# The low part of the first weight chunk in four pieces, its products between the others

### What does this kernel compute?

```python
def rmsnorm(x, g):
    return x * lax.rsqrt(jnp.mean(x * x, axis=-1, keepdims=True) + EPS) * g

xn = rmsnorm(h, norm_mix[l])                 # 512 tokens x 1024
proj = xn @ w_in[l]                          # q, keys and values of three branches, u, v, gates
q, kvc, kvs, kvw, uv, g_raw = jnp.split(proj, SPLITS, axis=-1)
k_cmp = compress(kvc[:, :, 0], ...)          # compressed blocks
o_nsa = nsa_attention(q, k_cmp, v_cmp, ...)
...                                          # spatial gating, merge, cross-attention, SwiGLU, final norm
```

### Which lines change?

VectorE makes the low part of chunk 0 in four pieces of 512 columns, each ahead of the low part of x of the same k-tile; three count on a new semaphore, the fourth on the old one. The low part of chunk 1 is made behind that of x's k-tile 4, ahead of those of k-tiles 5 to 7. On TensorE the four products with the low part of chunk 0 stand behind the high products of each k-tile; chunk 1's stand where they stood.

```diff
--- before.py
+++ after.py
@@ -274,7 +274,7 @@
         last_loaded = [sem(f"last_loaded{m}") for m in range(LAST_FEW)]
         first_loaded = [sem(f"first_loaded{u}") for u in range(4)]
         chunk_used = sem("chunk_used")
-        first_hi, hi_ready, lo_ready = sem("first_hi"), sem("hi_ready"), sem("lo_ready")
+        first_hi, hi_ready, first_lo, lo_ready = sem("first_hi"), sem("hi_ready"), sem("first_lo"), sem("lo_ready")
         zeros_ready = sem("zeros_ready")
         xhi_ready, xlo_ready, memhi_ready = sem("xhi_ready"), sem("xlo_ready"), sem("memhi_ready")
         xsq_ready, xsum_ready = sem("xsq_ready"), sem("xsum_ready")
@@ -644,13 +644,20 @@
                 dve.tensor_tensor(low(i)[:, :], raw(i)[:, :], hi(i).bitcast(F32), ALU.subtract).then_inc(lo_ready, 1)
 
             for k in range(KT):
+                if k < 4:
+                    cols = slice(k * T, (k + 1) * T)
+                    if k < 3:
+                        dve.wait_ge(first_hi, k + 1)
+                    else:
+                        dve.wait_ge(hi_ready, 1)
+                    dve.tensor_tensor(slots[SLOT[0]][1][:, cols], raw(0)[:, cols], WH[:, 0, cols].bitcast(F32),
+                                      ALU.subtract).then_inc(first_lo if k < 3 else lo_ready, 1)
                 dve.wait_ge(xhi_ready, k + 1)
                 dve.wait_ge(xsq_ready, k + 1)
                 dve.scalar_tensor_tensor(XL[:, k, :], XRAW[:, k, :], GMIX[:, k:k + 1], XH[:, k, :].bitcast(F32), ALU.mult,
                                          ALU.subtract).then_inc(xlo_ready, 1)
                 if k == 4:
-                    lower(0)
-            lower(1)
+                    lower(1)
             dve.wait_ge(xsq_ready, KT)
             step(dve.tensor_tensor(XSQ[:, 0:4, :], XSQ[:, 0:4, :], XSQ[:, 4:8, :], ALU.add))
             step(dve.tensor_tensor(XSQ[:, 0:2, :], XSQ[:, 0:2, :], XSQ[:, 2:4, :], ALU.add))
@@ -976,17 +983,26 @@
                     pe.wait_ge(xhi_ready, k + 1)
                     for j in range(4):
                         pe.matmul(dst[j][:, :], w[:, u * T + j * P:u * T + (j + 1) * P], XH[:, k, :], start=k == 0, stop=False)
+                    if half == 0:
+                        if u < 3:
+                            pe.wait_ge(first_lo, u + 1)
+                        else:
+                            pe.wait_ge(lo_ready, 1)
+                        for j in range(4):
+                            pe.matmul(dst[j][:, :], low(i)[:, u * T + j * P:u * T + (j + 1) * P], XH[:, k, :], start=False,
+                                      stop=False)
                     for v in [u - 1] * (u > 0) + [u] * (u == 3):
                         pe.wait_ge(xlo_ready, 4 * half + v + 1)
                         for j in range(4):
-                            pe.matmul(dst[j][:, :], w[:, v * T + j * P:v * T + (j + 1) * P], XL[:, 4 * half + v, :], start=False,
-                                      stop=False)
-                w = low_of(i)
-                for u in range(4):
-                    k = 4 * half + u
-                    for j in range(4):
-                        ins = pe.matmul(dst[j][:, :], w[:, u * T + j * P:u * T + (j + 1) * P], XH[:, k, :], start=False,
-                                        stop=k == KT - 1)
+                            ins = pe.matmul(dst[j][:, :], w[:, v * T + j * P:v * T + (j + 1) * P], XL[:, 4 * half + v, :],
+                                            start=False, stop=False)
+                if half == 1:
+                    w = low_of(i)
+                    for u in range(4):
+                        k = 4 * half + u
+                        for j in range(4):
+                            ins = pe.matmul(dst[j][:, :], w[:, u * T + j * P:u * T + (j + 1) * P], XH[:, k, :], start=False,
+                                            stop=k == KT - 1)
                 ins.then_inc(chunk_used, 1)
 
             pe.wait_ge(xsum_ready, 2)
```

### What did one profiled run look like?

The page is one execution under the profiler, slowest core; times in us unless marked ns, Lnnn a source line. Parts: engine busy times, 40 slices in busy tenths (PEclk is TensorE's granted clock), DMA queues, the critical chain, the costliest instruction groups (busy, mean ns, idle before and its releaser), DMA issues.

```text
span 243.8 us, 3216 instructions; the slowest of 8 cores (239.3 to 243.8 us)
## 1 busy us (share of the span) xinstructions
PE 231.6 (95%) x1316; PEld 129.0 (53%) x1316; DVE 77.6 (32%) x169; ACT 70.1 (29%) x134; POOL 10.4 (4%) x24
## 2 busy tenths in 40 slices
PE   8779999999999999999979999889999999999992
PEld 8648889955643444557636977633323323533320
DVE  1266953500527659563092231020101101100001
ACT  5677201062153557344421312220110110120002
POOL 2000404000000101000000000000000000000000
PEclk9988889988898999999998888999888888889989
DMA  5999999999999999999999999579999999999971
GB/s 147 305 333 330 341 341 337 321 343 337 323 325 354 335 339 336 335 313 345 336 343 351 335 348 331 203 226 327 300 335 328 352 335 347 331 347 339 295 278 43
DMA packets 12516, 76.58 MB, mean 314 GB/s; under 512 B 1363, under 2 KB 1620, under 8 KB 4054
## 3 DMA queue, kind: packets, MB, share of 16 engines
q1 hardware_dynamic: 12358, 76.25, 94.0%
q10 hardware_dynamic: 144, 0.13, 0.2%
HBM read 76.12 MB, written 0.26 MB: 313 GB/s over the span
## 4 chain that ended last, share of the span: by engine, by line
PE 59%; issue 30%; DMA 4%; DVE 2%; SPq 1%; ACT 1%; POOL 1%; POOLq 0%; DVEq 0%; ACTq 0%
PE lin L933 20%; DMA x_raw<-xT 4%; PE lin L1032 3%; PE lin L1057 3%; PE heads L1216 3%; PE score L1057 2%; PE score L1216 2%; PE lin L1011 2%; PE score L1076 2%; PE turn L1084 2%; PE score L988 2%; PE lin L1046 2%; PE heads L1095 2%; PE turn L988 2%; PE turn L946 1%
## 5 line engine op out<-in xcount | busy, mean ns | idle before, releaser
L933 PE MATMUL lin<-w_raw,h_turned 128*64 128x512 f32 (+1 forms) x224 | 49.8, 602 | 0.2 <-issue 0.2
L933 PEld LDWEIGHTS lin<-w_raw,h_turned 128*64 128x64 f32 x224 | 17.0, 150 | 27.6 <-issue 25.4
L933 PE MATMUL lin<-w_raw,xc 128*64 128x512 f32 x96 | 24.7, 651 | 0.0
L933 PE MATMUL lin<-w_raw,hidden 128*64 128x512 f32 x72 | 17.6, 641 | 0.0
L881 DVE SCALAR_TENSOR_TENSOR ffn_tanh<-ffn_tanh,turn 128x256 f32<-128x256 f32 (+1 forms) x6 | 2.4, 400 | 43.7 <-ACT ffn_tanh L614 43.7
L644 DVE TENSOR_TENSOR w_lo<-w_raw,w_hi 128x2048 fp32r<-128x2048 f32 x7 | 16.0, 2286 | 0.9 <-ACT w_hi L458 0.9
L448 ACT ACTIVATE tok<-lin,rq 128x512 f32<-128x512 f32 (+1 forms) x7 | 4.4, 628 | 36.3 <-PE lin L933 28.3
L458 ACT ACTIVATE w_hi<-w_raw 128x2048 fp32r<-128x2048 f32 x6 | 11.5, 1911 | 7.8 <-PE lin L1057 5.7
L933 PEld LDWEIGHTS lin<-w_raw,xc 128*64 128x64 f32 x96 | 6.4, 146 | 10.9 <-issue 10.9
L933 PEld LDWEIGHTS lin<-w_raw,hidden 128*64 128x64 f32 x72 | 5.3, 145 | 11.3 <-issue 10.2
L649 DVE SCALAR_TENSOR_TENSOR x_lo<-x_raw,x_hi 128x512 fp32r<-128x512 f32 x8 | 6.0, 752 | 14.2 <-ACT x_sq L468 14.2
(11 more groups left out here) (245 smaller groups left out, 388.0 us busy)
## 6 DMA issues: line engine op xcount, KB each, us to landing
w_raw<-wst SPq DMA_DIRECT2D x65, 1024.0 KB, 16.1
w_raw<-wst SPq DMA_DIRECT2D x4, 512.0 KB, 25.5
w_raw<-w SPq DMA_DIRECT2D x4, 256.0 KB, 6.3
x_raw<-xT SPq DMA_DIRECT2D x2, 512.0 KB, 10.6
mem_raw<-memT SPq DMA_DIRECT2D x1, 1024.0 KB, 9.9
cst<-cst SPq DMA_DIRECT2D x1, 848.0 KB, 17.4
x_raw<-xT SPq DMA_DIRECT2D x3, 256.0 KB, 6.0
xc<-xcT SPq DMA_DIRECT2D x1, 512.0 KB, 15.3
```

Source lines behind the costliest of these rows:

```text
L933: ins = pe.matmul(dst[s * OWN:(s + 1) * OWN, 0:width], x, w[:, (2 * u + s) * width:(2 * u + s + 1) * width], start=first and u == 0, stop= ...
```

### What were the times without the change?

| what | value |
|---|---|
| time, median of 3 runs | 245.35 us (244.15 to 245.58) |
| the profiled execution's own time | 245.56 us |
| its span on the slowest core (core 3) | 243.8 us |
| spans of the eight cores | 239.3 to 243.8 us |
| mean granted TensorE clock, core 3 | 0.903 |
| TensorE (PE) busy | 231.6 us, 95% |
| VectorE (DVE) busy | 77.6 us, 32% |
| ScalarE (ACT) busy | 70.1 us, 29% |
| moved by DMA | 76.58 MB, mean 314 GB/s |
| DMA engines' busy share, 6 to 152 us | 0.9 or more in every slice of 6.1 us |
| the same, 160 to 170 us | 0.89 |
| granted clock, 18 to 36 us | 0.81 |

### What was expected?

TensorE bounds the first 36 us, the transfers the end. Keys-stage waits of 0.9 + 0.3 + 1.8 = 3.0 us go, less 0.3 us for clock or late transfers: 2.7 us, giving 242.6 us, range 241.0 to 244.8.

### What happened to the run time?

The edit saved 0.6% of the run time.

| | before | changed |
|---|---|---|
| time, median of 14 runs each | 245.52 us (244.15 to 246.67) | 243.85 us (242.13 to 244.74) |
| ratio, with 95% interval | | 0.994 (0.992 to 0.996), 1.0 to 2.0 us, some 1.5 us |
| the profiled execution's own time | 245.56 us | 243.08 us |
| span of the slowest core | 243.8 us (core 3) | 241.3 us (core 0) |
| spans of the other seven | 239.3 to 243.2 us | 237.8 to 240.9 us |

The ratio leaves out executions in which one die ran over 1% longer than the other at a lower clock; the medians of all 14 differ by 1.7 us.

The account below looks back on a forecast made before the run.

Parts of the forecast that it names:

- VectorE's one operation of 2.29 us: Keys stage: TensorE waits 1.79 us for chunk 0's low part; four pieces of 0.6 to 0.7 us end that wait.
- the low products of k-tile 0: Keys stage: four products, about 1 us, fill some 0.9 us of TensorE's 1.29 us wait for k-tile 1's high part.
- The sum of 3.0 us in the keys stage: TensorE's waits for k-tile 1, k-tile 3 and chunk 0's low part shrink by 0.9 + 0.3 + 1.8 us.
- The term of 0.3 us for k-tile 3: Keys stage: with more work in hand, TensorE's 0.32 us wait for the high part of k-tile 3 goes.
- chunk 1 would start at about 19 us: Keys stage: the second chunk starts there instead of at 22.27 us; its high part, ready at 18.2 us, is just in time.
- the end follows the transfers: End of kernel: transfers run at full share nearly throughout and the last chunks are waited for, 1.9 us.
- 3.2 us of idle transfers: From 150 to 160 us transfers lacked a free slot; slots freed 3 us earlier let the gain pass to the end.
- The 0.3 us taken off for clock and late transfers: Deduction from the 3.0 us for denser work losing granted clock or transfers landing too late in between, leaving 2.7 us.
- The way to a slower kernel: Denser TensorE work lowers the clock, weights come late, the gain is given back: 246.0 us; chance of over 1% slower 0.05.

### Why the time fell by 1.5 us and not by 2.7

Forecast were 242.6 us, 2.7 us less than before; measured were 243.85 us, 1.5 us less by the ratio of 0.994 and 1.7 us by the medians. That lies in the stated range, 241.0 to 244.8 us, but not in the likelier class: a gain of over 1% had been given 0.50, one within 1%, which came, 0.45.

The main cause of what was measured: VectorE made the low part of chunk 0 early and in pieces, and the 2.1 to 2.4 us for which TensorE's products had stood idle in the keys stage went to 0.1 us or less (means of cores 0 to 3 and of 4 to 7). Two things took part of that back.

- The granted clock. From 12 to 36 us it was 0.88, 0.88, 0.93 and 0.93 on cores 4 to 7 before and 0.83 on all four changed, and the start of the sums behind the keys stage moved by 1.5 us there (34.6 to 33.1 us); on cores 0 to 3, with 0.82 to 0.87 before and 0.83 changed, it moved by 2.4 us (35.3 to 32.9).
- The stream of weights, on cores 4 to 7. Their 1.7 us at the cross-attention came down to 0.1 us at the end, while their products' waits for weights grew from 3.1 to 4.2 us per core. With 9.75 MB less to transfer the same four cores, at an equal granted clock (0.943 and 0.945), did not wait for weights and ended 3.2 us sooner, and 2.4 us sooner by the means over all executions at that clock.

Cores 0 to 3, mean 242.3 to 240.6 us, waited for weights 0.8 us per core before and 0.2 us changed, so the stream took nothing back there. Cores 2 and 3, whose mean clock was 0.903 before and 0.901 and 0.900 changed, ended 2.3 and 4.0 us sooner; cores 0 and 1, whose clock fell from 0.911 and 0.917 to 0.905 and 0.899, ended 0.6 us sooner and 0.1 us later. Over the 14 executions of the changed kernel the mean span of cores 0 to 3 follows their mean clock: 239.2 to 239.8 us in the four at 0.909, 240.2 to 241.9 us in the ten at 0.896 to 0.905; that of cores 4 to 7 shows no such order. The time is the slowest core's, and after the change all eight ended near one another, at 237.8 to 241.3 us, some held by the stream and some by TensorE at its granted clock. Whether the lower clock of cores 0 and 1 came of the change isn't shown; in the pair with fewer transfers the mean clock of cores 0 to 3 went the other way, from 0.924 to 0.937.

Point by point.

- That VectorE's one operation of 2.29 us, started late, held TensorE back, and that four pieces would end this wait: right. The pieces take 0.69 us each, and with VectorE's part of the change alone, TensorE in its old order and at full clock, the sums started about 2 us sooner (at 31.3 to 31.6 us in place of 33.4). The Trainium skill, "Perfetto Trace Analysis", section "Optimizing Scalar/DVE Operations", says that where ScalarE or VectorE has time to spare but holds others up, smaller instructions may let the work be done sooner. The trace agrees: VectorE is busy for 32% of the span, and the split costs it 4 x 0.69 - 2.29 = 0.5 us that nobody waits for.
- That the low products of k-tile 0 would fill some 0.9 us of a wait of 1.29 us: right in kind. On cores where that wait was 0.9 or 0 us they could fill no more than that.
- The sum of 3.0 us in the keys stage (0.9 + 0.3 + 1.8): mis-sized. It was read from core 3 alone, the slowest, and there it held (3.3 us measured). But core 3 had the largest waits, 3.1 us of its products, while core 2 had waited 1.1 us for the low part and not at all for the high one. The term of 0.3 us for k-tile 3 was misread: the 0.32 us were idle time of the weight loads, and the products show none there. And the clock took its part on cores 4 to 7. The mean gain of the eight cores was 1.9 us, and 2.4 us between cores at full clock on two other chips (33.4 us before, 31.0 changed).
- That chunk 1 would start at about 19 us, its high part just in time: 19.74 us on core 0, with the high part ready at 18.50 us. Right, with 1.2 us to spare.
- That the end follows the transfers, as the last chunks are waited for 1.9 us, and that the gain passes to it through 3.2 us of idle transfers: the step that failed. Both figures were core 3's. The 1.9 us were waits of the weight loads; the products of core 3 ran on without idle time, so its end was not the stream's, and its gain of 3.3 us in the keys stage stood at the end in full (4.0 us). The idle time of the transfers from 150 to 170 us was 3.8, 1.8, 2.2, 4.4, 0.2, 0, 0 and 0.2 us on the eight cores: six of them had less than the 2.7 us that were to pass through it. Cores 4 to 7, at a mean granted clock of 0.937 in place of 0.909, had been at the stream's pace already; what they gained came back as waits: for weights in the large stages 3.8 us before and 5.3 us after on core 6.
- The 0.3 us taken off for clock and late transfers: too little. On cores 0 and 1 it was the clock that gave gain back: core 0 stood 1.7 us ahead at the cross-attention and 0.8 us ahead at the last chunk, its granted clock from 170 to 200 us at 0.82 after 0.85 and from 200 to 225 us at 0.88 after 0.92, with no wait for weights. Whether the denser work drew it down or this execution happened to have less of it isn't settled; one profile of each stands against the other.
- The way to a slower kernel (246.0 us, denser work that draws the clock down earlier and for longer, and waits for late weights that return): the time did not come, but both of its parts did, on cores 4 to 7. All eight cores were at 0.81 without a break from 14 to 34 us in the changed kernel; before, cores 6 and 7 fell to it only at 26 us and cores 0 and 1 were back at 1.00 for some microseconds around 24 us. The pair with fewer transfers has it too, less strongly: 0.83 to 0.89 from 12 to 36 us on cores 4 to 7 before, 0.83 changed. An estimate of what it cost on cores 4 to 7 up to the sums, TensorE's busy time in windows of 1 us times one less the granted clock: 2.0 us before, 3.7 us changed.

The pace of the stream itself, read where its share is 1.00, is 337 and 342 GB/s on core 0; 76.25 MB at 340 GB/s are 224 us, and with 6 us of start and some 8 us behind the last transfer (an estimate from the share of 0.52 between 225 and 240 us on core 6) that makes 238 us, near the 238 to 241 us at which the cores end. So the stream's limit and that of TensorE at its granted clock lie within some 3 us of one another here. The Trainium skill, "HBM Reference", section "Specifications (TRN2)", puts the effective rate of a core at about 358 GB/s where both cores of a pair stream. Our cores come to 94 to 96% of that; by it alone the same sum would be 213 + 14 = 227 us, an estimate from that page, and the measured rate decides.

### What carries over to other kernels?

In a kernel on several cores, work out a gain for every core, not for the slowest one: the slowest core of one execution has the largest waits by selection, and what it can win the others may not. A full stream of transfers (share 1.00) does not yet say that it sets the end: look at whether the products wait for it, in the rows of PE and not of the weight loads, and at which granted clock. On cores where they do wait, a gain on TensorE comes back as longer waits; on cores where they don't, it passes on, unless the clock takes it. To see what such a change is worth by itself, run both kernels with a stretch of the transfers left out, and compare cores of equal clock.

### What did the runs show of the hardware?

The granted clock is not one for all cores of a die. On two of the chips used, pairs of cores differed for most of a run. One kernel's cores 0 and 1 were at 0.81 from 18 to 170 us while cores 2 and 3 of the same die kept 1.00 up to 100 us; cores 0 and 2 started the cross-attention's products at 167.1 and 150.7 us and ended at 257.0 and 243.0 us. A window of core 0 of that kernel (VectorE's part alone), and the same window of core 0 of the changed kernel on that chip:

```profile
60.00:100.00 40.00, 40.00 (x271) 18.26 (x271) 22.66 (x76) 17.60 (x41) 1.87 (x3) 0.81 1.00 332
```

```profile
60.00:100.00 40.00, 40.00 (x311) 19.40 (x311) 24.33 (x81) 20.55 (x45) 1.87 (x3) 1.00 1.00 330
```

The Trainium skill, "TensorE: Matmul & The Clock Gate", section "Seeing it yourself", tells of a current limiter that takes a whole die down to 13/16 of the clock when several of its cores are busy with dense matmuls. The level agrees with the 0.81 of these rows, between the levels of 1.2 and 2.4 GHz; that it takes whole dies doesn't agree: here it took pairs of cores, and in the changed kernel core 0 kept 1.00 up to 225 us beside seven working cores. What decides which pair falls stays open.

A transfer share of 1.00 goes with both kinds of core. On that chip the changed kernel's core 0, at a clock of 1.00, was idle for 4.0 of the 30 us from 170 us on and waited 13.2 us for weights in all; core 6, at 0.81, was busy for 30.0 of them and never waited, and the spans were 243.3 and 245.2 us.

With one chunk in three loaded as half rows (4 KB in place of 8 KB in one piece), the transfers moved 276 to 296 GB/s in most windows of 10 us, where whole rows went at some 330 to 345, at the same share of busy time.
